# Splits ahead of modulation tiles in the odd projection, and dilated values with the probabilities as moving operand

**Trace summary.** How to read it: one execution, slowest core, us unless ns; L and a number is a source line. 1 busy time by engine, 2 the same in 40 slices (tenths; PEclk the granted TensorE clock), 3 DMA queues, 4 the chain that set the end, 5 groups by cost and what they waited for, 6 DMA issues and landing times.

```text
span 896.0 us, 16790 instructions
## 1 busy us (share of the span) xinstructions
PE 796.3 (89%) x6581; PEld 753.6 (84%) x6581; DVE 594.7 (66%) x856; ACT 424.0 (47%) x665; POOL 66.2 (7%) x72
## 2 busy tenths in 40 slices
PE   3499998977889999999976667999899899999996
PEld 3399995666879999999976667999778899999995
DVE  3966777788668999754473334876535878887444
ACT  4344474314246666653343222544534666666332
POOL 0200117000200000000000000620000000000000
PEclk9799996596989999999988888999899999999998
DMA  9999894303438998655614455665505378865501
GB/s 363 340 275 322 276 305 153 106 24 124 141 95 246 290 286 264 204 212 199 223 51 162 163 170 178 230 225 203 171 1 141 107 218 245 244 217 189 195 39 48
DMA packets 160052, 171.24 MB, mean 191 GB/s; under 512 B 5178, under 2 KB 142339, under 8 KB 158979
## 3 DMA queue, kind: packets, MB, share of 16 engines
q1 hardware_dynamic: 153667, 147.50, 51.8%
q0 software_dynamic: 6336, 23.07, 7.2%
HBM read 169.50 MB, written 1.05 MB: 190 GB/s over the span
## 4 chain that ended last, share of the span: by engine, by line
PE 73%; DVE 15%; DMA 8%; issue 2%; ACT 1%; SPq 1%; DVEq 0%; POOLq 0%; ACTq 0%
PE acc L1119 46%; PE big L1119 13%; DMA ada_raw<-in_ada_w 7%; DVE w_lo L752 4%; DVE mod_acc L821 2%; DVE qk L306 2%; PE big L1278 2%; PE aux L1179 1%; PE acc L1283 1%; DVE mod_acc L999 1%; PE big L1393 1%; PE aux L1255 1%; DVE mod_acc L762 1%; DVE work L795 1%; DVE rstd L783 1%
## 5 line engine op out<-in xcount | busy, mean ns | idle before, releaser
L1119 PE MATMUL acc<-h_hi,w_hi 128*128 128x256 f32 x1248 | 358.6, 287 | 36.2 <-DVE w_lo L752 17.5
L1119 PE MATMUL acc<-h_lo,w_hi 128*128 128x256 f32 x1248 | 354.3, 284 | 0.0
L1119 PE MATMUL acc<-h_hi,w_lo 128*128 128x256 f32 x1248 | 354.1, 284 | 0.0
L752 DVE TENSOR_TENSOR w_lo<-w_raw,w_hi 128x1024 fp32r<-128x1024 f32 x220 | 266.3, 1235 | 106.4 <-ACT w_hi L498 106.3
L1119 PEld LDWEIGHTS acc<-h_hi,w_hi 128*128 128x128 f32 x1248 | 244.0, 195 | 39.5 <-issue 19.8
L498 ACT ACTIVATE w_hi<-w_raw 128x1024 fp32r<-128x1024 f32 x220 | 224.5, 1050 | 94.2 <-PE big L1119 62.4
L1119 PEld LDWEIGHTS acc<-h_lo,w_hi 128*128 128x128 f32 x1248 | 244.0, 195 | 0.3
L1119 PEld LDWEIGHTS acc<-h_hi,w_lo 128*128 128x128 f32 x1248 | 243.6, 195 | 0.0
L1119 PE MATMUL big<-hid_hi,w_hi 128*128 (+1 forms) x352 | 97.5, 277 | 0.0
L1119 PE MATMUL big<-hid_lo,w_hi 128*128 (+1 forms) x352 | 97.2, 276 | 0.0
L1119 PE MATMUL big<-hid_hi,w_lo 128*128 (+1 forms) x352 | 97.2, 276 | 0.0
(11 more groups left out here) (191 smaller groups left out, 887.5 us busy)
## 6 DMA issues: line engine op xcount, KB each, us to landing
w_raw<-in_ffn_w_up SPq DMA_DIRECT2D x88, 512.0 KB, 5.0
ada_raw<-in_ada_w POOLq DMA_DIRECT2D x44, 512.0 KB, 5.9
w_raw<-in_ffn_w_down SPq DMA_DIRECT2D x44, 512.0 KB, 4.0
w_raw<-in_odd_w_in SPq DMA_DIRECT2D x40, 512.0 KB, 4.6
ada_raw<-in_ada_w SPq DMA_DIRECT2D x36, 512.0 KB, 5.7
w_raw<-in_even_w_in SPq DMA_DIRECT2D x32, 512.0 KB, 6.3
ada_first<-in_ada_w SPq DMA_DIRECT2D x5, 1024.0 KB, 8.0
w_raw<-in_even_w_out SPq DMA_DIRECT2D x8, 512.0 KB, 5.7
```

The lines of the kernel that those rows point to most:

```text
L752: dve.tensor_tensor(w_lo[:, n % SPLIT, part], w_raw[:, n % RAW, part], w_hi[:, n % SPLIT, part].bitcast(F32), ALU.subtract).then_inc(s_lo, 1)
L1119: ins = pe.matmul(dst, lhsT, rhs, start=start and n == 0, stop=stop and n == 2, skip_group_check=True)
```

**Starting point.**

- median of 3 runs: 898.32 us (897.17 to 906.54)
- profiled execution, its own time: 897.63 us
- its span: 896.0 us
- PE busy: 796.3 us (89%)
- DVE busy: 594.7 us (66%)
- ACT busy: 424.0 us (47%)
- DMA: 171.24 MB, mean 191 GB/s
- chain that ended last: PE 73%, DVE 15%, DMA 8%, issue 2%
- of which DMA ada_raw<-in_ada_w: 7%

**Reference program.**

```python
mod = c_act @ ada_w[l] + ada_b[l]
sh1, sc1, g1, sh2, sc2, g2 = jnp.split(mod[:, None, :], 6, axis=-1)
h = _rmsnorm(x, norm_mix_g[l]) * (1.0 + sc1) + sh1
z = h @ odd_w_in[o_i]
q_c, k_c, v_c = jnp.split(z[..., :n_c], 3, axis=-1)
o_c = _dilated_attention(q_c.reshape(shape_c), k_c.reshape(shape_c), v_c.reshape(shape_c), slopes)
o_d = _multiscale_pool(z[..., n_c:], pool_w[o_i], pool_scale[o_i])
mixed = jnp.concatenate([o_c.astype(h.dtype), o_d], axis=-1) @ odd_w_out[o_i]
x = x + g1 * mixed
```

**Patch.** Three things are edited.

- The order in the odd projection: in units 0 to 8 VectorE splits the unit before it takes its ada_w tiles (it was after). The first twelve tiles rotate over four buffers instead of two; the two new ones lie where the pooling works later, and GpSimd waits for tile 11 before it writes there. SyncE issues the tiles ahead of the unit's weights, the first four ahead of all the odd weights.
- The dilated steps: the reciprocal of the sum is taken one step after the exponential, ScalarE scales the 128x384 probabilities by it, and these are turned. In the value product the values are the stationary operand and the turned probabilities the moving one, so that its output already lies with features on the partitions; VectorE's scaled copy (ctok) and TensorE's turn of it are gone, and ScalarE puts the output into place straight from the product.
- The last steps: step 11 stands ahead of the rounding of the pooled half on ScalarE and VectorE, step 12 ahead of the first half product on TensorE, and there is one step less at the end of each list.

```diff
             for p in range(N_OI + N_OO):
+                while j < 24 and (j < 4 or used_after[j - (4 if j < 12 else 2)] + 6 <= p):
+                    late_tile(j)
+                    j += 1
                 if p < N_OI:
                     load(0, OI + p, columns(odd_w_in[0])[:, :, ODD[p] * 256:(ODD[p] + 1) * 256])
...
-                while j < 24 and (j < 2 or used_after[j - 2] + 6 <= p):
-                    late_tile(j)
-                    j += 1
...
+        late_raw = at("late_raw", [P, 2, 1024], F32, arena + 52 * K)
+        late_home = [ada_raw[:, 0, :], ada_raw[:, 1, :], late_raw[:, 0, :], late_raw[:, 1, :]]
+        late_slot = [j % 4 if j < 12 else j % 2 for j in range(24)]
...
 # ScalarE
+                if 0 <= q < STEPS:
+                    act.wait_ge(sum_turned, q + 1)
+                    nc.scalar.activation(cs[q % 4], cs[q % 4], ACT.Copy, scale=stat[:, q % 4, 3:4]).then_inc(scaled, 1)
...
-            nc.scalar.activation(h_hi[:, 4:8, :], work[:, 4:8, :], ACT.Copy).then_inc(h_hi_ready, 1)
-            for s in range(BESIDE_ENDS, STEPS + 4):
+            for s in range(BESIDE_ENDS, STEPS + 3):
                 dilated(s)
+                if s == BESIDE_ENDS:
+                    nc.scalar.activation(h_hi[:, 4:8, :], work[:, 4:8, :], ACT.Copy).then_inc(h_hi_ready, 1)
...
 # VectorE
+                if 0 <= q < STEPS:
+                    dve.wait_ge(exp_done, base + q + 1)
+                    dve.reciprocal(stat[:, q % 4, 3:4], stat[:, q % 4, 2:3]).then_inc(sum_turned, 1)
...
-                    dve.tensor_scalar(ctok[:, j % 2, (r % 2) * DH:(r % 2 + 1) * DH], big[:, 2, r % 2 * DH:(r % 2 + 1) * DH],
-                                      stat[:, r % 4, 3:4], None, ALU.mult).then_inc(out_taken, 1)
...
+                if p < FIRST_HEADS:
+                    split_lo(0, OI + p + SPLIT)
                 for _ in range(LATE_TILES[p]):
                     late_tile(j)
                     j += 1
-                split_lo(0, OI + p + SPLIT)
-            mixed_lo(MIX_AT[1] + 1, slice(4, 8))
-            for s in range(BESIDE_ENDS, STEPS + 3):
+                if p >= FIRST_HEADS:
+                    split_lo(0, OI + p + SPLIT)
+            for s in range(BESIDE_ENDS, STEPS + 1):
                 dilated(s)
+                if s == BESIDE_ENDS:
+                    mixed_lo(MIX_AT[1] + 1, slice(4, 8))
...
 # TensorE
-                    pe.matmul(dst, probs[:, kt * P:(kt + 1) * P], v, start=(kt == 0), stop=False, skip_group_check=True)
+                    pe.matmul(dst, v, probs[:, kt * P:(kt + 1) * P], start=(kt == 0), stop=False, skip_group_check=True)
...
-                    pe.wait_ge(exp_done, base + r + 1)
+                    pe.wait_ge(scaled, r + 1)
...
-                    pe.transpose(big[:, 3, 0:P], ctok[:, j % 2, :], ident).then_inc(out_turned, 1)
...
             dilated(11)
+            dilated(12)
             pe.wait_ge(z_evicted, N_EI + N_OI)
             half_of(0, (4, 5, 6, 7), pooled, True)
-            dilated(12)
             dilated(13)
             half_of(1, (4, 5, 6, 7), pooled, True)
```

More of the change, by code:

```diff
@@ L216, in encoder @@
         cpt = at("cpt", [P, 2, ROW], F32, arena + 48 * K)
-        ctok = at("ctok", [P, 2, P], F32, arena + 51 * K)
         PADW = T + 16
@@ L253, in encoder @@
         rest_landed = [sem(f"rest_landed{i}") for i in range(2)]
-        late_landed = [sem(f"late_landed{i}") for i in range(2)]
+        late_landed = [sem(f"late_landed{i}") for i in range(4)]
         last_landed = [sem(f"last_landed{i}") for i in range(2)]
@@ L269, in encoder @@
             sem("out_taken"), sem("out_turned"), sem("out_placed"))
-        wrapped = sem("wrapped")
+        wrapped, sum_turned, scaled = sem("wrapped"), sem("sum_turned"), sem("scaled")
         lb_diff, lb_exp, lb_ready, gate_act, gates_ready, gla_done, diag_taken, att_copied, att_ready = (
@@ L389, in late_tile @@
             def late_tile(j):
[L391 to L394, removed]
+                k, q, slot = j // 3, j % 3, late_slot[j]
+                sp.wait_ge(ada_used, ADA3 + max([0] + [i + 1 for i in range(j) if late_slot[i] == slot]))
+                sp.dma_start(late_home[slot], ada_w[1, k * P:(k + 1) * P, 2048 + q * 1024:3072 + q * 1024]).then_inc(
+                    late_landed[slot], 16)
             used_after = [p for p, count in enumerate(LATE_TILES) for _ in range(count)]
@@ L467, in _ @@
             pool.wait_ge(s_odd, 32)
+            pool.wait_ge(ada_used, ADA3 + 12)
             u = zo[:, 18:20, :].rearrange("p u (g t) -> p (u g) t", g=2)
@@ L659, in dilated @@
             def dilated(s):
-                base, r = STEPS, s - 2
+                base, q, r = STEPS, s - 1, s - 2
+                if 0 <= q < STEPS:
+                    act.wait_ge(sum_turned, q + 1)
+                    nc.scalar.activation(cs[q % 4], cs[q % 4], ACT.Copy, scale=stat[:, q % 4, 3:4]).then_inc(scaled, 1)
                 if 0 <= r < STEPS:
@@ L670, in dilated @@
                                          accum_out=stat[:, s % 4, 2:3]).then_inc(exp_done, 1)
-                if s >= 5 and s % 2:
-                    j = (s - 5) // 2
-                    act.wait_ge(out_turned, base // 2 + j + 1)
+                if s >= 4 and s % 2 == 0:
+                    j = (s - 4) // 2
+                    act.wait_ge(attended, base + 2 * j + 2)
                     nc.scalar.activation(by_residue(work[:, j // 2, :])[:, 2 * (j % 2):2 * (j % 2) + 2, :],
-                                         big[:, 3, 0:P].rearrange("p (r b) -> p r b", r=2), ACT.Copy).then_inc(out_placed, 1)
+                                         big[:, 2 + j % 2, 0:P].rearrange("p (r b) -> p r b", r=2),
+                                         ACT.Copy).then_inc(out_placed, 1)
             def odd_step(p):
@@ L712, in _ @@
             act.wait_ge(pool_taken, 4)
-            nc.scalar.activation(h_hi[:, 4:8, :], work[:, 4:8, :], ACT.Copy).then_inc(h_hi_ready, 1)
-            for s in range(BESIDE_ENDS, STEPS + 4):
+            for s in range(BESIDE_ENDS, STEPS + 3):
                 dilated(s)
+                if s == BESIDE_ENDS:
+                    nc.scalar.activation(h_hi[:, 4:8, :], work[:, 4:8, :], ACT.Copy).then_inc(h_hi_ready, 1)
                 if s == STEPS:
                     preload(ACT.Sqrt)
-                if s in (12, STEPS + 3):
+                if s in (12, STEPS + 2):
                     half = 0 if s == 12 else 1
@@ L991, in late_tile @@
                 if j < 24:
-                    dve.wait_ge(late_landed[j % 2], 16 * (j // 2 + 1))
+                    home = late_home[late_slot[j]]
+                    dve.wait_ge(late_landed[late_slot[j]], 16 * late_slot[:j + 1].count(late_slot[j]))
                 else:
+                    home = ada_raw[:, j % 2, :]
                     dve.wait_ge(last_landed[j % 2], 16 * (j // 2 - 11))
@@ L996, in late_tile @@
                 if k == 0:
-                    ins = dve.tensor_scalar(sums, ada_raw[:, j % 2, :], cact[:, 0:1], None, ALU.mult)
+                    ins = dve.tensor_scalar(sums, home, cact[:, 0:1], None, ALU.mult)
                 else:
-                    ins = dve.scalar_tensor_tensor(out=sums, in0=ada_raw[:, j % 2, :], scalar=cact[:, k:k + 1], in1=sums,
-                                                   op0=ALU.mult, op1=ALU.add)
+                    ins = dve.scalar_tensor_tensor(out=sums, in0=home, scalar=cact[:, k:k + 1], in1=sums, op0=ALU.mult, op1=ALU.add)
                 ins.then_inc(ada_used, 1)
@@ L1065, in dilated @@
             def dilated(s):
-                base, r = STEPS, s - 3
+                base, q = STEPS, s - 1
+                if 0 <= q < STEPS:
+                    dve.wait_ge(exp_done, base + q + 1)
+                    dve.reciprocal(stat[:, q % 4, 3:4], stat[:, q % 4, 2:3]).then_inc(sum_turned, 1)
                 if s < STEPS:
@@ L1404, in dil_values @@
                     v = zo[:, 12 + h // 4, kt * T + (h % 4) * DH:kt * T + (h % 4 + 1) * DH]
-                    pe.matmul(dst, probs[:, kt * P:(kt + 1) * P], v, start=(kt == 0), stop=False, skip_group_check=True)
+                    pe.matmul(dst, v, probs[:, kt * P:(kt + 1) * P], start=(kt == 0), stop=False, skip_group_check=True)
                 for side in (0, 1):
                     v = zo[:, 14 + 2 * t + side, h * DH:(h + 1) * DH]
-                    ins = pe.matmul(dst[64 * side:64 * side + 64, :], probs[:, T + 64 * side:T + 64 * side + 64], v,
+                    ins = pe.matmul(dst[:, 64 * side:64 * side + 64], v, probs[:, T + 64 * side:T + 64 * side + 64],
                                     start=False, stop=True, skip_group_check=True)
@@ L1434, in dilated @@
                     pe.wait_ge(probs_kept, base + r + 1)
[L1435 to L1443, removed]
-                    pe.transpose(big[:, 3, 0:P], ctok[:, j % 2, :], ident).then_inc(out_turned, 1)
+                    j, side = r // 2, r % 2
+                    if side == 0 and j >= 2:
```

(9 more changed lines are left out.)

**Forecast.** The prediction took a tile-fetch and split loop, not TensorE, to bound odd units 2 to 10. Its terms, 38 - 2 + 2 + 2 - 2, gave 38 us less: 860 us, range 851 to 871.

**After the run.** Faster: a run takes 4.2% less time than it did.

The changed kernel took 860.97 us in the median of four runs (856.19 to 866.12), beside 897.75 us (894.92 to 906.54) for the kernel before; the ratio is 0.9576 with a 95% interval of 0.9494 to 0.9658. The profiled execution has a span of 863.3 us, where before had 896.0.

What follows compares the result with a forecast made beforehand.

Steps and rivals of the forecast that it cites:

- The loop: Odd projection's units 2 to 10: VectorE's wait for an ada_w tile (6.26 us) before a 2.28 us split holds TensorE.
- Its size: Odd projection: about 42 us less, 38 with a dilated step and some stalls, another 2 us off for the DMA.
- the 325: DMA in the odd units: 3.67 MB in 11.3 us, or 325 GB/s, where it moved 170; close.
- The dilated steps: Eight output turns on TensorE, 0.26 us each, go: 2 us gained; the value products keep their number.
- The end: Chain to the output projection: one VectorE hop and a turn less gain 2 us; steps 11 give about 2 back.
- The sum: Whole kernel: 38 - 2 + 2 + 2 - 2 = 38 us less, giving 860 us.
- a tile is asked for about two units before its use: Odd projection after the change: tiles asked for about two units (11 us) ahead, so TensorE sets the pace.
- The rival that the units keep their pace: Tiles ahead of loads in one queue keep odd units' pace, scalings become exposed: about 907 us; slower by over 1%: 0.02.
- ScalarE's sixteen scalings: Dilated steps: ScalarE gains a scaling of some 0.6 us a step, under slack; exposed only in the rival.

**Why the prediction was right, and where its terms were not.**

**The loop, right.** The prediction said that TensorE wasn't the limit in units 2 to 10, and that a loop of tile fetch, add and split was. That is the main cause of the gain. VectorE stood waiting for a tile of ada_w ahead of the split that TensorE needed, 56.4 us in all (48.5 and 7.9), and the next tile was asked for only behind that split: one round of about 11 us for each unit of 5.65 us. Taking the tiles out of the way of the splits brought the stretch from the first odd matmul to the scores of dilated step 1 from 105.4 to 61.1 us. With only VectorE's order changed, splits ahead of tiles, it was 64.3 us and the kernel took 858.91 us; with only the four homes and the early fetch 60.6 us and 854.0 us. The prediction credited both halves together; either one is enough, and the whole change is no faster than the homes and the early fetch alone.

**Its size, too small.** The prediction had 42 us and took off 4 for a dilated step and stalls and 2 for the DMA, 36 in all. Measured were 44.3. The stalls weren't there: VectorE waited for no tile and TensorE for no split. The DMA did move 330 GB/s over 30 us, about the 325 that the prediction had worked out and thought tight, and still nothing waited for it. A dilated step does stand in the stretch, 1.0 us, but the units made up for it, as unbroken they followed one another every 5.5 us and not every 5.65. And the half unit ahead of the scores of dilated step 1, which the sum left out, took 2.8 us instead of 4.62.

The list of waits alone would have given much less, 27.8 us. The stretches by windows show the rest, in the kernel before (us, busy time of each engine with its instructions, granted clock, DMA share, GB/s):

```profile
470.40:557.40 87.00, 59.17 (x394) 56.93 (x392) 31.59 (x28) 24.73 (x35) 0.00 (x0) 0.82 0.49 169
```

and in the changed kernel:

```profile
468.00:522.50 54.50, 54.50 (x457) 54.37 (x457) 37.11 (x41) 28.26 (x43) 0.00 (x0) 0.95 0.75 242
```

Eight units at 5.65 us are 45.2 us, the dilated step among them is 1.0, and before they took 87.0. Of the 40.8 us between, 27.8 are waits; the other 13.0 are matmuls that ran slower, at a mean granted clock of 0.82 of full speed. (Added up from half-us slices, TensorE's busy time there lost 12.8 us to the clock.) Behind seven of the eight waits the clock stood at half of full speed for some 3 to 6 us, the lower of its two levels; only behind the shortest, 1.97 us, it stayed up. Two stretches of the kernel before, the first behind a wait of 4.75 us, the second around the wait of 1.97 us:

```profile
480.00:485.00 5.00, 4.61 (x21) 4.61 (x22) 0.34 (x1) 0.00 (x0) 0.00 (x0) 0.50 0.70 231
...
520.00:530.00 10.00, 8.03 (x68) 7.82 (x67) 3.56 (x3) 2.49 (x3) 0.00 (x0) 1.00 0.44 151
```

Half a unit behind a wait took 4.62 us, where one within a full stretch takes 2.8. The Trainium skill, page "TensorE: Matmul & The Clock Gate", section "What's actually happening", has TensorE at 1.2 GHz by default and at 2.4 GHz once activity releases it; the trace agrees, with 0.50 behind the waits of the broken stretch and 1.00 from 480 us on in the unbroken one. The prediction had the 13 us in its sum because it compared start times of units and not waits.

The Trainium skill, page "DMA: Bandwidth & Descriptors", section "Rules for kernel authors", says to issue a DMA early, compute, and wait on its semaphore late. The trace agrees: with only the four homes and the early fetch, VectorE's waits for these tiles fell from 56.4 us to 1.9.

**The dilated steps, wrong.** The step that failed: eight turns (transpositions) of the output on TensorE go, 0.26 us each, so 2 us are gained, since the value products keep their number. They keep their number and not their time. In the kernel before, one step within a unit and the start of the next:

```profile
583.39 0.63 PE big L1393 x2
...
584.88 0.39 PE big L1405 x4
585.27 0.27 PE big L1408 x4
585.54 5.65 PE acc L1119 x48
591.19 0.63 PE big L1393 x2
```

and in the changed kernel:

```profile
550.90 0.63 PE big L1402 x2
...
552.39 0.58 PE big L1415 x4
552.97 0.23 PE big L1418 x4
553.20 5.65 PE acc L1128 x48
558.86 0.62 PE big L1402 x2
```

The value products are L1405 and L1408 before, L1415 and L1418 after; each float32 product has two records. With values stationary, each of the two long products streams 128 columns of probabilities instead of 64 of values: 0.58 us for the two instead of 0.39, and the four together take 0.81 instead of 0.66. From scores to scores a step went from 7.80 to 7.96 us. And the turn wasn't worth its row: a step with one took 7.86 us (591.19 to 599.05 us), 0.06 more than one without, as the 48 matmuls behind it then took 5.46 us of the chain instead of 5.65. From step 1 to step 10 the stretch grew from 71.2 to 72.3 us.

**The end, nearly right.** The prediction had 2 us gained by a VectorE hop and a turn less, and 2 lost because dilated step 11 holds up the pooled half. From the scores of step 10 to the first sum of squares it went from 44.7 to 43.8 us, 0.9 gained; the two terms can't be told apart there, since dilated step 12 has moved too. With the 1.1 us lost between steps 1 and 10, the dilated part is worth nothing: with the dilated steps and the last steps changed alone, the kernel took 902.85 us beside 900.6, ratio 1.0013 (0.9966 to 1.0059).

**The sum.** Forecast was 38 us less, and the medians say 36.8. The terms say otherwise: 44.3 us in the first units and none in the steps. Two of the first four runs were some 9 us longer than the others, and one of these, the profiled one, lost 11.5 us in the even layer, ahead of the first instruction that the change moves; 6.8 of them went in 1584 matmuls that ran 4% wider apart at the same granted clock. The same kernel once more took 855.43 us beside 898.07, 42.6 less. So the centre of the range was met in part because a gain counted too small met a run that was slow for another reason. That a tile is asked for about two units before its use held: the changed kernel's tiles from the fifth to the ninth were added 10.8 to 15.5 us after their fetch was issued. The rival that the units keep their pace did not come true, and ScalarE's sixteen scalings of 0.62 us stayed under slack but for one wait of TensorE of 2.3 us, at dilated step 12.

**What to carry to other kernels.**

When one engine serves two streams in order, and the one that waits for memory stands ahead of the one that feeds TensorE, count how many units one round of the loop (ask, land, use, free) spans. Here letting it span two or more was worth the whole excess, by more buffers and an earlier fetch, or all but 3 to 4 us of it, by another order alone; both together brought no more. Price such a loop from the start times of units and not from the sum of waits, since the matmuls behind each wait were slower as well. A short instruction's row in the chain is not what its removal gives: look at the spacing of steps with and without it, and cost a swapped operand by the columns that it makes the moving side stream.

**What the runs showed of the hardware beyond what was expected.**

The DMA engines held 330 GB/s over 30 us for weights and tiles in one queue, with every transfer in time. The slower clock took 13.0 us beside 27.8 us of waits, about half as much again; with VectorE's order alone three waits of at most 1.4 us were left, and the clock stood at 1.00 from 465 to 530 us. In single runs, one of the changed kernel and the one with the dilated part alone, a whole feed-forward layer's matmuls ran 4% wider apart (189.4 us instead of 182.6, 177.0 instead of 170.5) at a granted clock of 1.00 and with no wait among them; why is open.
